# Picks of the first expert layers written twice side by side and turned by one single-pass product each

**Profiler page.** One profiled execution on the slowest core, in us unless ns is written; L12 is line 12 of the kernel. 1 busy time (PEld: TensorE's weight loads), 2 busy tenths in 40 slices (PEclk: granted clock), 3 DMA queues, 4 the chain that ended last, 5 costly groups with the idle time before them and its releaser, 6 DMA issues. The chain is left out here.

```text
span 2354.3 us, 29279 instructions
## 1 busy us (share of the span) xinstructions
PE 2210.3 (94%) x11084; PEld 1804.7 (77%) x11084; DVE 1819.5 (77%) x2179; ACT 1489.7 (63%) x1879; POOL 34.7 (1%) x53
## 2 busy tenths in 40 slices
PE   8889999899899997998999798999999999999996
PEld 6767888696678886866887567888888888888885
DVE  2578999655889997756553667888898888989897
ACT  3438888532488885533443454777787777877774
POOL 0000000000000000000000000000000000000000
PEclk9979999899799999999999898999999999999999
DMA  8269999544599986515661208998998989989892
GB/s 289 76 243 354 357 354 349 186 131 151 213 364 349 352 319 187 157 37 197 220 216 67 58 1 329 333 393 324 336 380 322 394 324 346 370 328 388 323 360 90
DMA packets 315296, 621.87 MB, mean 264 GB/s; under 512 B 13436, under 2 KB 108380, under 8 KB 315152
## 3 DMA queue, kind: packets, MB, share of 16 engines
q1 hardware_dynamic: 310848, 608.43, 72.3%
q0 software_dynamic: 3872, 11.28, 1.6%
q10 hardware_dynamic: 432, 0.23, 0.1%
HBM read 618.84 MB, written 1.06 MB: 263 GB/s over the span
## 5 line engine op out<-in xcount | busy, mean ns | idle before, releaser
L952 DVE TENSOR_TENSOR block_lo<-gu_raw,block_hi 128x1024 fp32r<-128x1024 f32 x396 | 468.7, 1221 | 56.6 <-ACT block_hi L864 49.7
L864 ACT CAST block_hi<-gu_raw 128x1024 fp32r<-128x1024 f32 x396 | 410.1, 1051 | 73.0 <-PE ps L759 39.1
L759 PE MATMUL ps<-block_hi,xe_hi 128*128 128x512 f32 x792 | 314.2, 397 | 0.6 <-DVE xe_lo L977 0.6
L759 PE MATMUL ps<-block_hi,xe_lo 128*128 128x512 f32 x792 | 309.7, 391 | 0.0
L759 PE MATMUL ps<-block_lo,xe_hi 128*128 128x512 f32 x792 | 309.2, 390 | 0.0
L1341 DVE TENSOR_TENSOR block_lo<-gu_raw,block_hi 128x1024 fp32r<-128x1024 f32 x256 | 298.6, 1219 | 9.2 <-ACT block_hi L1229 7.5
L952 DVE TENSOR_TENSOR block_lo<-dn_raw,block_hi 128x1024 fp32r<-128x1024 f32 x198 | 235.3, 1223 | 38.9 <-ACT block_hi L864 35.2
L1229 ACT CAST block_hi<-gu_raw 128x1024 fp32r<-128x1024 f32 x256 | 252.3, 1049 | 10.6 <-PE ps L1090 9.5
L864 ACT CAST block_hi<-dn_raw 128x1024 fp32r<-128x1024 f32 x198 | 203.8, 1049 | 39.3 <-PE ps L759 36.5
L1090 PE MATMUL ps<-block_hi,pair_x 128*128 128x512 f32 x512 | 205.5, 401 | 0.0
L1090 PE MATMUL ps<-block_lo,pair_x 128*128 128x512 f32 x512 | 202.2, 395 | 0.0
(11 more groups left out here) (447 smaller groups left out, 3956.3 us busy)
## 6 DMA issues: line engine op xcount, KB each, us to landing
gu_raw<-moe_w_gate SPq DMA_DIRECT2D x99, 1024.0 KB, 8.4
gu_raw<-moe_w_up SPq DMA_DIRECT2D x99, 1024.0 KB, 8.4
dn_raw<-moe_w_down SPq DMA_DIRECT2D x99, 1024.0 KB, 9.2
gu_raw<-w_gate SPq DMA_DIRECT2D x64, 1024.0 KB, 7.5
gu_raw<-w_up SPq DMA_DIRECT2D x64, 1024.0 KB, 7.5
dn_raw<-w_down SPq DMA_DIRECT2D x64, 1024.0 KB, 7.5
gu_raw<-even_w_in SPq DMA_DIRECT2D x12, 1024.0 KB, 11.0
gu_raw<-ffn_w_gate SPq DMA_DIRECT2D x11, 1024.0 KB, 5.5
```

The lines of the kernel that those rows point to most:

```text
L759: mm = pe.matmul(PS[:, part, :], (B.xehi, B.xelo)[pa][e % 2][:, k, :], (B.whi, B.wlo)[pw][:, b, (k % 2) * 512:(k % 2 + 1) * 512], start=(k ...
L864: nc.scalar.copy(B.whi[:, wide_buffer(ph, block), :], src).then_inc(s.dn_hi if block[2] == 2 else s.gu_hi, 1)
L952: nc.vector.tensor_tensor(B.wlo[:, b, :], wide_raw(ph, *block)[0], B.whi[:, b, :].bitcast(F32), SUB).then_inc(s.dn_lo if block[2] == 2 els ...
```

**Timings so far.**

- median of 3 runs: 2360.31 us (2357.86 to 2361.27)
- profiled execution, own time: 2356.7 us
- its span in the profile: 2354.3 us
- PE (TensorE matmul) busy: 2210.3 us, 94%
- PEld (TensorE weight load, overlaps PE) busy: 1804.7 us, 77%
- DVE (VectorE) busy: 1819.5 us, 77%
- ACT (ScalarE) busy: 1489.7 us, 63%
- block_lo in the two packed phases, L1341, gate and up: x256, 298.6 us, 1219 ns each
- gate and up products with block_hi, L1090: x512, 205.5 us, 401 ns each

**Task.**

```python
def grouped_moe(x, router_w, router_b, w_gate, w_up, w_down):
    scores = sigmoid(x @ router_w)
    ...                     # 1 of 4 groups, then the top 2 experts inside it
    combine = einsum('tk,tke->te', gate, one_hot(idx, 16))
    out = 0
    for e in range(16):
        h = silu(x @ w_gate[e]) * (x @ w_up[e])        # w: 1024 x 512
        out = out + combine[:, e:e + 1] * (h @ w_down[e])
    return out

def first_block(x, ...):
    for i in range(2):
        ...                                            # mixer, layer norm
        f = grouped_moe(x, router_w, router_b, w_gate[i], w_up[i], w_down[i])
        x = layer_norm(ALPHA * x + f, ln2_g[i], ln2_b[i])
    return x
```

**Modification.** Each pick is now written twice side by side, as 128 columns, by the same VectorE instruction with its input row read twice. The product that turned a pick into the two halves of the partitions by two plain float32 products with 64 columns of weights is now one single-pass product with 128 columns. For that the identity is kept in a tile of the single-pass type, loaded on its own and written by a ScalarE copy at the start. The fetch of the combine weights takes one product for each pick in place of two, still in plain float32. The gather reads the first 64 columns of each pick. To make room the second expert's picks of a pair take the place of pair_h, and pair_h that of the second half of pair_gate_up, for which ScalarE's copy of the up results also waits for the low part of the expert before. A filler product for idle TensorE is 480 in place of 512 columns wide.

```diff
--- before.py
+++ after.py
@@ -151,7 +151,8 @@
     B.dn = [sb(f"dn_raw{s}", [P, 2, D]) for s in range(RING)]
     B.x = sb("x", [P, NT, D])
     NCON = 4 * P + 40 + HALF
-    B.con = sb("con", [P, NCON])
+    B.con = sb("con", [P, NCON - P])
+    B.unit = sb("unit", [P, P], F32R)
     B.small = sb("small", [P, 176])
     B.posm = sb("posm", [P, NT, 24])
     B.comb = sb("comb", [P, NT, 24])
@@ -181,8 +182,8 @@
 
     B.gut = sb("pair_gate_up", [P, 2, 512], offset=at_sg)
     B.hs = sb("pair_hT", [P, 4, 2, HALF], F32R, offset=at_sg + 4096)
-    B.hp = sb("pair_h", [P, 4, HALF], offset=at_hT)
-    B.Pp = sb("pair_pick", [P, 2, NT, HALF], F32R, offset=at_pick)
+    B.hp = sb("pair_h", [P, 4, HALF], offset=at_sg + 2048)
+    B.Pp = sb("pair_pick", [P, 2, (at_hT - at_pick) // 4], F32R, offset=at_pick)
     B.PT2 = [sb("pair_pickT0", [P, 2, NT, P], F32R, offset=at_pick + 1024),
              sb("pair_pickT1", [P, 2, NT, P], F32R, offset=at_hT + 1024)]
     arena = at[0]
@@ -215,14 +216,16 @@
     B.cy = sb("cold_y", [P, D], offset=at_y)
 
     PS = nc.alloc_psum_tensor("ps", [P, 8, 512], F32)
-    ident = B.con[:, 0:P]
-    before = B.con[:, P:2 * P]
-    ones = B.con[:, 2 * P:3 * P]
-    iota = B.con[:, 3 * P:4 * P]
-    first16 = B.con[:, 4 * P:4 * P + 16]
-    index16 = B.con[:, 4 * P + 16:4 * P + 32]
-    rank = B.con[:, 4 * P + 32:4 * P + 40]
-    fold = B.con[:, 4 * P + 40:4 * P + 40 + HALF]
+    unit = B.unit[:]
+    ident = unit.bitcast(F32)
+    unit_in = sb("unit_in", [P, P], offset=at_xs)
+    before = B.con[:, 0:P]
+    ones = B.con[:, P:2 * P]
+    iota = B.con[:, 2 * P:3 * P]
+    first16 = B.con[:, 3 * P:3 * P + 16]
+    index16 = B.con[:, 3 * P + 16:3 * P + 32]
+    rank = B.con[:, 3 * P + 32:3 * P + 40]
+    fold = B.con[:, 3 * P + 40:3 * P + 40 + HALF]
 
 
     def wait(eng, s, v):
@@ -1131,28 +1134,30 @@
                     pe.wait_ge(sem(made_), NT * ph.r + t + 1)
                 for dc in range(4):
                     k = 4 * half + dc
-                    mm = pe.matmul(PS[:, half, dc * P:(dc + 1) * P], part[:, t, k * P:(k + 1) * P], B.Pp[:, :, t, :],
+                    mm = pe.matmul(PS[:, half, dc * P:(dc + 1) * P], part[:, t, k * P:(k + 1) * P], B.Pp[:, :, t * P:t * P + HALF],
                                    start=(dc == 0 and t == 0 and part is B.xhi), stop=False, skip_group_check=True)
         mm.then_inc(s.gathered, 1)
+
+    def twice(a_, t):
+
+        return B.Pp[:, a_, t * P:(t + 1) * P]
 
     def pe_pair_pickT(pe, ph, bank):
 
         for a_ in range(2):
             for t in range(NT):
                 c = (a_ * NT + t) * P
-                for r0 in (0, HALF):
-                    mm = pe.matmul(PS[r0:r0 + HALF, bank, c:c + P], B.Pp[:, a_, t, :].bitcast(F32), ident,
-                                   start=True, stop=True, skip_group_check=True)
+                mm = pe.matmul(PS[:, bank, c:c + P], twice(a_, t), unit, start=True, stop=True,
+                               skip_group_check=True)
         mm.then_inc(s.pickT, 1)
 
     def pe_pair_weights(pe, ph, j, bank):
 
         for a_ in range(2):
             for t in range(NT):
-                for r0 in (0, HALF):
-                    mm = pe.matmul(PS[r0:r0 + HALF, bank, a_:a_ + 1], B.Pp[:, a_, t, :].bitcast(F32),
-                                   B.comb[:, t, 2 * j + a_:2 * j + a_ + 1], start=(t == 0), stop=(t == NT - 1),
-                                   skip_group_check=True)
+                mm = pe.matmul(PS[:, bank, a_:a_ + 1], twice(a_, t).bitcast(F32),
+                               B.comb[:, t, 2 * j + a_:2 * j + a_ + 1], start=(t == 0), stop=(t == NT - 1),
+                               skip_group_check=True)
         mm.then_inc(s.pickT, 1)
 
     def pe_pair_scatter(pe, ph, e):
@@ -1232,6 +1237,8 @@
 
         act.wait_ge(*used(ph, e, part, 3))
         wait(act, s.t_done, 2 * (ph.experts * ph.r + e))
+        if part:
+            wait(act, s.ht_lo, 2 * (ph.experts * ph.r + e))
         nc.scalar.copy(B.gut[:, part, :], PS[:, part, :]).then_inc(s.gut_out, 1)
 
     def act_pair_silu(act, ph, e):
@@ -1346,7 +1353,8 @@
         wait(dve, s.pickT, 2 * (ph.experts // 2 * ph.r + j))
         for a_ in range(2):
             for t in range(NT):
-                ins = nc.vector.tensor_scalar(B.Pp[:, a_, t, :], iota[:, 0:HALF],
+                ins = nc.vector.tensor_scalar(twice(a_, t).rearrange("p (h c) -> p h c", h=2),
+                                              iota[:, 0:HALF].unsqueeze(1).to_broadcast([P, 2, HALF]),
                                               B.posm[:, t, 2 * j + a_:2 * j + a_ + 1], None, EQ)
         ins.then_inc(s.pick, 2)
 
@@ -1857,7 +1865,7 @@
     def pe_idle_work(pe, bank, count):
 
         for _ in range(count):
-            pe.matmul(PS[:, bank, :], ident, B.con[:, 0:512], start=True, stop=True)
+            pe.matmul(PS[:, bank, 0:480], ident, B.con[:, 0:480], start=True, stop=True)
 
     def pe_before_turn(pe, ph):
 
@@ -3201,7 +3209,8 @@
     with nc.Block() as block:
         @block.sync
         def _(sp):
-            sp.dma_start(B.con[:], a["con"]).then_inc(s.con_in, 16)
+            sp.dma_start(unit_in[:], a["con"][:, 0:P]).then_inc(sem("unit_in"), 16)
+            sp.dma_start(B.con[:], a["con"][:, P:NCON]).then_inc(s.con_in, 16)
             sp.dma_start(built[0][4][:], memory).then_inc(sem("mem_inM0"), 16)
             for ph, b in zip(phases, built):
                 if isinstance(ph, Packed):
@@ -3221,6 +3230,7 @@
 
         @block.tensor
         def _(pe):
+            pe.wait_ge(sem("unit"), 1)
             pe.wait_ge(s.con_in, 16)
             for n, (ph, b) in enumerate(zip(phases, built)):
                 if isinstance(ph, Packed):
@@ -3237,6 +3247,8 @@
 
         @block.scalar
         def _(act):
+            act.wait_ge(sem("unit_in"), 16)
+            nc.scalar.copy(unit, unit_in[:]).then_inc(sem("unit"), 1)
             for n, (ph, b) in enumerate(zip(phases, built)):
                 if isinstance(ph, Packed):
                     act_packed_phase(act, ph)
```

**Forecast.** VectorE was taken to set the pace in the steady part; +3.3 (picks) - 1 (layer heads) - 1.5 (first experts) + 0.4 (start) = +1.2 us gave 2361.5 us, 8 times in 10 between 2354.5 and 2367.5 us.

**Effect.** Run time stayed within half a per cent, up by 0.46%.

The changed kernel took 2369.07 us (median of 5 runs, 2364.53 to 2378.21) beside 2357.86 us of the kernel before (2354.97 to 2361.27): a ratio of 1.0046, 95% interval 1.0024 to 1.0067. It is slower by 11 us and outside the range of the prediction. Beside the experiments it ran again, at 1.0058 (1.0046 to 1.0070).

The account below looks back on a forecast made before the run.

Parts of the forecast that it names:

- VectorE sets the pace in the steady part: Steady part of the first two expert layers: VectorE leads, while TensorE waits 0.5 us in every pair for y_lo.
- What is swallowed costs nothing: Expert pairs: TensorE's saving counts only where TensorE leads; the forecast sets no cost for a longer wait for y_lo.
- Its slower rival, 2366 us: All 16 pairs: copied row costs VectorE 0.27 us or more each, y_lo wait swallows TensorE's saving; slower given 0.24.
- Four wider picks cost VectorE 0.24 us per pair: Picks on VectorE: 64 more elements about 0.06 us each, four per pair 0.24 us, over 14 pairs +3.3 us.
- The turning takes 0.42 us in place of 1.0: Turning of the picks on TensorE, per pair: four single passes in place of 16, 0.6 us saved.
- The fetch of the weights saves 0 to 0.2 us: Weight fetch on TensorE, per pair: half of 16 passes (about 0.55 us), each loading twice as wide a pick.
- At the head of each layer the shorter turning gains 0.5 us: Layer heads, turned picks needed before the first expert's products: about -0.5 us each, -1 us in the sum.
- In the first experts, at low clock, it gains 1.5 us in all: First expert or two of each layer, TensorE's clock still low: its saving counts, -1.5 us together.
- The start costs 0.4 us: Kernel start: one more small load and a copy ahead of the first product, +0.4 us.

**Why the prediction was wrong.**

It forecast 2361.5 us, no change that matters; measured were 2369 us, a ratio of 1.0046 (1.0024 to 1.0067).

The main cause: TensorE, spared about 0.6 us in every pair of experts in a stage that VectorE leads, waited that much longer in one place, for y_lo (the low part of an expert's output, which VectorE reads out of the bank that TensorE writes next) ahead of the turning of gate and up results (their transposing by a product): 0.4 to 0.5 us before, 1.1 to 1.2 us after. Such a wait was at times followed by a stretch in which TensorE ran at half clock (1.2 in place of 2.4 GHz). The mean time at half clock in an execution, 2 x (1 - mean granted clock) x span, rose from 182 us (24 runs of the kernel before) to 199 us (6 runs of the changed kernel beside them). That is worth up to 8.5 us, half of the 17, of the 10.7 us between the mean times of these runs.

Four measurements carry that. With TensorE's old, longer products put back alone, the kernel took 7 us less than the changed one, 1.0015 of before, with 184 us at half clock. With the changed products kept and the turning ones repeated, six more in every pair, it took 4 us less, 1.0033 of before, with 191 us at half clock. With useless products put directly into the wait, it stood at 1.0028, again with 191 us. With all products of TensorE as before and only VectorE's y_lo delayed, so that the wait grew to 1.2 us, half-clock stretches appeared in the middle of both packed phases, as in the changed kernel, and the time at half clock was 200 us beside 183. So the wait by itself brings the stretches. Filling it took back 4 to 7 us; some 8 us more at half clock than in the kernel before stayed with it filled, and their cause is open.

Point by point:

- VectorE sets the pace in the steady part, and TensorE's saving there is swallowed by the wait for y_lo. Right: two experts, from one y_lo to the next but one, took 35.48 us before and 35.61 after, and an extra operation of 0.68 us on VectorE lengthened them by 0.58 us.
- What is swallowed costs nothing. This is the step that failed. It was not even stated: the prediction wrote that TensorE's saving counts only where TensorE leads, and gave the longer wait no price. Its slower rival, 2366 us, was built on VectorE's cost alone. What the runs showed in its place: with the longer wait the time at half clock grew by 17 us, worth up to 8.5 us, and filling the wait took back 8 us of it and 4 us of time. The forecast terms themselves, as measured, come to about +2 us (1.8 for VectorE, 0.2 for the start, no gain at the heads, the gain in the first experts not settled), near the +1.2 us forecast; that is partly luck, as a cost put too high and gains that did not come cancelled.
- Four wider picks cost VectorE 0.24 us per pair. The direction was right, the size twice too large: a pick went from 248 to 282 ns, the pair from 35.48 to 35.61 us, 0.13 us. The cost per element had been taken from an operation with two inputs. Over 14 pairs it is 1.8 us in place of 3.3.
- The turning takes 0.42 us in place of 1.0. Right in kind: what it adds to TensorE's stream, read from the starts of the last product ahead and the second behind less two usual steps of 0.23 us, went from 1.22 to 0.46 us, about 0.77 us saved.
- The fetch of the weights saves 0 to 0.2 us. Wrong in sign: what it adds, read the same way, went from 0.76 to 0.90 us. The 16 passes started in pairs 58 ns apart, 29 ns a pass; the eight with twice the columns of weights started 111 ns apart. The Trainium skill, "TensorE: Matmul & The Clock Gate", section "LDWEIGHTS (loading the stationary operand)", puts a weight load at its columns divided by 1.2, in ns, which gives as an estimate 107 ns for 128 columns and 53 for 64; the trace is near that for 128 and well below it for 64.
- At the head of each layer the shorter turning gains 0.5 us. No gain: the fetch of the weights behind it waits for pair_x, the gathered tokens, before 2.0 us and after 3.1 us.
- In the first experts, at low clock, it gains 1.5 us in all. Not settled: from the first pick to the second y_lo a layer took 67.2 and 66.6 us before and 65.0 and 67.7 us after, by one half-clock stretch more or less.
- The start costs 0.4 us. The first product began 0.17 us later in the changed kernel, and 0.47 us later in the kernel before with the identity part alone (its own tile, load and copy, and the narrower filler). That one measured 1.0013 (1.0004 to 1.0021), with 4 us more at half clock; which of its parts does that was not tried, and the kernel with this part, the wider picks and the old products had only 2 us more.

What stays open: in the two profiles of the changed kernel 6.8 and 13.6 us of the half-clock time stand in the middles of the packed phases, where the kernel before has none. The rest of the 17 us lies at the ends of the phases and in the mixers, where all kernels have such stretches, longer in one execution and shorter in the next, and it is not attributed. A delay on VectorE whose waits stayed at 0.7 us or less left the clock full in the middles, but the time at half clock was 195 us beside 189 us there too. Not each wait of 1.2 us is followed by a low clock either; what decides is not shown.

**What to carry to other kernels.**

Before sparing work on an engine, see from the waits whether it leads: here VectorE set the pace of two experts, and 0.6 us spared on TensorE bought nothing. On TensorE idleness is not free: where one wait grew from 0.5 to 1.2 us the granted clock fell at times. The changed kernel came out 0.5 to 0.6% slower, and 0.2 to 0.3% came back when the wait was filled. If TensorE's work does shrink beside a slower engine, keep the wait short or fill it. Read the mean granted clock of every run beside its time; clock x span then says roughly what the work costs, and too little where TensorE isn't the limit during the low clock.

**What the runs showed of the hardware.**

- Idle gaps of 1.1 to 1.7 us in a stream of products otherwise dense were at times followed by half-clock stretches of 3.4 or 6.8 us. In the profiles of the changed kernel (two), of the changed kernel with the old fetch of the weights, and of the kernel before with y_lo delayed, 30 such gaps stand in the middles of the packed phases; 12 had a stretch behind them, and no stretch began there without one. A gap of 1.52 us had none, one of 1.53 us had 6.8 us. In the kernels whose longest gap there was 0.9 us (other than in the first and last experts) no such stretch was seen. A delay of 0.58 us per pair that left gaps of 0.7 us and 0.1 us left the clock full there; one of 0.71 us per pair that made a gap of 1.2 us did not. The Trainium skill, "TensorE: Matmul & The Clock Gate", section "A second HAM failure mode: psum-queue depth-cycling", tells of a kernel whose frequent short idleness between groups of products makes the clock swing. The traces here agree in kind, though the gaps of 1.1 to 1.7 us come once or less in 35.6 us.
- The low clock began 0.9 to 2.3 us after the end of the gap. After the wait of 1.53 us that ended at 742.25 us it fell at 743.1 us, and the 16 passes of the turning took 2.84 us in place of 1.97:

```profile
742.25 2.84 PE L1108 MATMUL ps<-con,pair_gate_up 128*128 128x64 f32 x16 [1.53 <-DVE y_lo L1375]
```

- In the changed kernel a half-clock stretch of 3.4 us cost 0.9 us where TensorE had a wait of 1.2 us to give back, and one of 6.8 us cost 2.5 us.
- Where the times of a kernel scattered most, most of the scatter was the granted clock: over the 24 runs of the kernel before the standard deviation was 3.0 us for the time and 1.4 us for clock x span, and over six runs of the changed kernel 4.4 and 1.0 us. Of the kernels whose times scattered by about 1 us it is not so: with the wait filled it was 0.8 us for the time and 2.1 us for clock x span, as the clock is given to 0.001, which is 2.4 us.
